# Steps of a routed expert kernel packed tighter, with a rearranged head and end

## The chip, the cores and the metric

The kernel runs on one core of one Trainium2 chip. The metric is the device time of one execution in microseconds (us), as the median of the runs; smaller is better.

## The reference

One layer of a decoder trunk for 512 prompt tokens and 8 sample tokens with the same weights, all in float32, width 1024: a modulated RMSNorm, a mixer (retention heads and causal pooling) with an output projection, a gated residual, a second modulated RMSNorm, then a mixture of experts, a gated residual and a last RMSNorm. The part that matters here is the mixture:

```python
scores = jax.nn.sigmoid(jnp.dot(t, w_router)); biased = scores + router_bias
# the best 4 of 8 groups by their two highest, then the top 8 experts of 64
wts = sel / jnp.sum(sel, axis=-1, keepdims=True) * ROUTE_SCALE
hg = jnp.einsum('td,edf->tef', t, w_eg); hu = jnp.einsum('td,edf->tef', t, w_eu)
a = jax.nn.silu(hg) * hu * gates[:, :, None]
routed = jnp.einsum('tef,efd->td', a, w_ed)
shared = jnp.dot(jax.nn.silu(jnp.dot(t, w_sg)) * jnp.dot(t, w_su), w_sd)
...
x = x + g2 * (routed + shared);  y = rmsnorm(x, norm_f)
```

Each of the 64 experts has gate and up weights of 1024 x 256 and down weights of 256 x 1024, 3 MB in all. Each of the 520 tokens goes to 8 experts, 4160 rows in all.

## The kernel before

The mixer and the second norm come first. Then the shared expert runs over five token tiles (four of 128 rows, one of 8), while the router's choice is made on VectorE, and then come the routed experts.

Routed work is cut into units of 32 rows, and a step is 128 rows, four units, of one to four lists. The experts are ranked by how many rows they have (`rank_table`, `erank`); experts 0 to 2 are fixed at the first three ranks, so their weights can be loaded before the ranking is known. `CAP` says how many units each rank gets (176 units), `plan()` writes the order of the steps, `ring()` gives each expert one of six weight slots, and what is over a rank's units goes to a loop at the end (`loop_trip`, two steps a trip, at least one trip, which also takes the four ranks from `LOOP_RANK` on). A step gathers its rows of h2 from DRAM by an indirect DMA, transposes them, multiplies by gate and up (L1169), goes through ScalarE and VectorE, multiplies by down (L1191), scales (L1902, L1903), and adds the rows to `moe_sums` in DRAM by an accumulating indirect DMA (L817). The gather of a step is issued by POOL (L805) two steps ahead. SP's queue holds the gate and up loads (L667), each waiting for the step that last used its slot; ScalarE's queue holds the down loads (L1576).

The six slots share memory with earlier data: slot 5 with x, slot 4 with the transposed h2, slot 2 with the shared expert's weights. Their first loads wait until these are read: `early` in SP's program lists three of them, after `erank`.

`moe_sums` has two halves of 520 rows: a step with two kinds of lists scatters some of its rows into the second half. The first half begins as x2 (the residual), the second as zeros; the shared expert's rows are added to the first half by accumulating DMAs (`add_shared`). At the end both halves are loaded, POOL adds them (L857), TensorE puts the sum into a bank with an identity product (`both_sums`, L1377) and adds the rows of the last step by a one-hot product (`last_rows`, L1385), ScalarE squares, VectorE finishes the last norm (L2180 to L2187), and SP stores. The tiles come in the order `END_ORDER = (0, 4, 1, 2, 3)`.

Of the kernel before, what the change touches and what calls it, by code (L numbers as in the profile page):

```python
# [12 lines left out]
ds = bass.ds  # L13
# [28 lines left out]
CAP = 3 * [4] + [7] + 2 * [6] + 4 * [5] + 7 * [4] + 12 * [3] + 26 * [2] + 9 * [1]  # L42
LOOP_RANK = 51


def plan():

    ones = list(range(55, 64))
    twos = list(range(29, LOOP_RANK))
    threes = list(range(17, 29))  # L50
# [5 lines left out]
    one_new += [[[(r, 0, 4)]] for r in range(10, 17)]  # L56
# [4 lines left out]
    steps = [[(r, 0, 4)] for r in range(FIXED)]  # L61
    i = j = 0
    while i < len(two_new) or j < len(one_new):
        if i < len(two_new) and (j == len(one_new) or i * len(one_new) <= j * len(two_new)):
            steps += two_new[i]
            i += 1
        else:
            steps += one_new[j]
            j += 1
# [7 lines left out]
FIRST_SLOTS = [0, 1, 3, 5, 2, 4]  # L77
# [23 lines left out]
LOOP_SLOT = sorted((q for q in LAST_USE if q != X_SLOT), key=lambda q: LAST_USE[q])[:4]  # L101
LOOP_FREE = [max(LAST_USE[q] for q in LOOP_SLOT[2 * j:2 * j + 2]) for j in range(2)]
# [146 lines left out]
def build(nc, I, O):  # L249
    ctx = ExitStack()  # L250
    with ctx:  # L251
# [36 lines left out]
        hb = view(hb_at, (2, D))  # L288
        M = place(4 * NTOK + 4 * (PAD + NTOK) + 4 * NTOK + 8 * NTOK)
# [59 lines left out]
        zeros = view(R0 + 6464, (D,))  # L349
# [29 lines left out]
        yin = view(W, (NT, D))  # L379
        yin2 = view(W + NT * D, (NT, D))  # L380
# [3 lines left out]
        assert not {0, 1} & set(LOOP_SLOT[2:])  # L384
# [162 lines left out]
        def _(sp):  # L547
# [92 lines left out]
            def store_h2(t):  # L640
                sp.wait_ge(s_h2, t + 1)
                sp.dma_start(h2_dram[t * P:t * P + ROWS[t], :], hb[0:ROWS[t], t % 2, :]).then_inc(s_h2st[t % 2], 16)
# [8 lines left out]
            sp.wait_ge(s_zst, 16 * 5)  # L651
# [28 lines left out]
            for n in range(2):  # L680
                load_gate_up(n, FIRST_SLOTS[n])
                load_down(n, FIRST_SLOTS[n])
                if n == 0:
                    store_h2(3)
            store_h2(4)
            sp.wait_ge(s_h2, NT)
            load_gate_up(2, FIRST_SLOTS[2])
            load_down(2, FIRST_SLOTS[2])
# [60 lines left out]
        def _(pool):  # L749
# [42 lines left out]
            pool.wait_ge(s_zst, 16 * 5)  # L792
# [29 lines left out]
            def add_shared(n):  # L822

                if n == 0:
                    pool.wait_ge(s_xst, 16 * NT)
# [5 lines left out]
            add_shared(0)  # L831
            add_shared(1)
            gather(0, 0)
            add_shared(2)
            gather(1, 1)
            add_shared(3)
# [24 lines left out]
        def _(pe):  # L861
# [258 lines left out]
            def h2_tile(t):  # L1120
# [4 lines left out]
                transposes(hb[0:R, t % 2, :], R, (4, 5), s_h2T)  # L1125
# [1091 lines left out]
```

## Time and profile before

| | before |
|---|---|
| median of 3 runs | 965.63 us (964.93 to 968.71) |
| the profiled execution, its own time | 964.5 us |
| its span in the trace | 962.7 us |
| TensorE busy | 882.2 us, 92% of the span |
| VectorE, ScalarE, POOL busy | 344.9, 200.8, 162.1 us |
| DMA | 302.19 MB, mean 314 GB/s |

The span is the time from the first to the last recorded instruction of one profiled execution; the time beside it was taken of the same execution from outside. Busy times can overlap, and a busy engine is not by that the one that sets the time: what an engine waited for, and how full the DMA engines were in a stretch, is read beside it.

### The profile page before, as it was taken

To read this page: it belongs to the slowest core of one execution; us is meant where nothing else is said; L and a number is where in the kernel's file an instruction comes from. 1 tells how busy PE (TensorE), PEld (TensorE's weight loads), DVE (VectorE), ACT (ScalarE), POOL (GpSimd) and SP (SyncE) were. 2 spreads that over 40 slices of the span, in tenths; PEclk is the share of its full clock that TensorE was granted. 3 is DMA by queue.
4 is the path that set the end of the run, shared out by engine and by line. 5 is a ranking of instruction groups with operands and counts; after the bars stand their busy time and mean duration, and the time that the engine had idled before them with its cause. 6 is when DMAs were issued, how large, how long until landed. Compare 5 with 4: busy or idle time off the path is not lost. (4 is left out here: it accounts for less than half of the span.)

```text
span 962.7 us, 13934 instructions
## 1 busy us (share of the span) xinstructions
PE 882.2 (92%) x4903; PEld 417.6 (43%) x4903; DVE 344.9 (36%) x1018; ACT 200.8 (21%) x371; POOL 162.1 (17%) x137
## 2 busy tenths in 40 slices
PE   4898999989999999999999989998998987989977
PEld 2576654554554444343433334333433433344432
DVE  2334235444456433533332322232322222333234
ACT  5100111110121022122222222222221211222223
POOL 0000190000000112222111221122211211211232
PEclk9699999989999999999999999999998999999999
DMA  9997621074369799899999999999999999999963
GB/s 332 352 327 285 170 90 67 5 272 147 130 248 351 202 357 369 322 382 394 381 383 389 383 406 385 392 387 385 397 392 381 397 395 389 407 391 384 391 206 134
DMA packets 70237, 302.19 MB, mean 314 GB/s; under 512 B 9949, under 2 KB 15405, under 8 KB 45062
## 3 DMA queue, kind: packets, MB, share of 16 engines
q1 hardware_dynamic: 48328, 206.51, 55.0%
q0 software_dynamic: 14064, 38.16, 15.3%
q10 hardware_dynamic: 7776, 56.63, 14.2%
q8 instruction: 40, 0.66, 0.3%
q14 instruction: 29, 0.24, 0.1%
HBM read 279.61 MB, written 34.70 MB: 326 GB/s over the span
## 5 line engine op out<-in xcount | busy, mean ns | idle before, releaser
L1169 PE MATMUL bank<-arena 128*32 128x512 f32 (+2 forms) x1616 | 353.9, 600 | 14.4 <-DMA arena<-in_w_exp_up 14.2
L1169 PEld LDWEIGHTS bank<-arena 128*32 128x32 f32 (+2 forms) x1616 | 118.3, 133 | 206.8 <-issue 203.1
L1191 PE MATMUL bank<-arena 128*32 128x512 f32 (+2 forms) x808 | 179.1, 604 | 4.1 <-ACT arena L1518 2.1
L817 POOL DMA_INDIRECT moe_sums<-arena x43 | 68.7, 1598 | 408.5 <-DVE arena L2108 337.4
L1191 PEld LDWEIGHTS bank<-arena 128*32 128x32 f32 (+2 forms) x808 | 59.3, 135 | 88.6 <-issue 84.4
L897 PE MATMUL bank<-arena 128*128 128x128 f32 (+1 forms) x440 | 63.5, 288 | 28.8 <-DMA arena<-h_rows,arena 19.3
L1531 ACT ACTIVATE arena<-arena 128x1024 f32<-128x1024 f32 x44 | 54.7, 1243 | 164.5 <-DVE arena L1903 162.5
L897 PEld LDWEIGHTS bank<-arena 128*128 128x128 f32 (+1 forms) x440 | 55.9, 195 | 64.2 <-DMA arena<-h_rows,arena 34.0
L1891 DVE TENSOR_TENSOR arena<-arena,bank 128x256 f32<-128x256 f32 x48 | 20.3, 423 | 174.2 <-ACT arena L1512 174.2
L1902 DVE TENSOR_TENSOR arena<-bank,arena 128x512 f32<-128x512 f32 x48 | 33.3, 693 | 96.3 <-issue 94.4
L943 PE MATMUL bank<-arena 128*128 128x260 f32 x256 | 59.7, 394 | 1.4 <-DVE arena L1685 1.4
L1538 ACT ACTIVATE arena<-bank 128x512 f32<-128x512 f32 x90 | 48.9, 596 | 49.0 <-PE bank L897 49.0
L2053 DVE TENSOR_TENSOR arena<-arena 128x320 bf16<-128x320 f32 (+4 forms) x77 | 43.4, 563 | 41.2 <-issue 41.2
L1116 PE MATMUL bank<-arena 128*128 128x512 f32 x128 | 57.9, 610 | 0.0
L965 PE MATMUL bank<-arena 128*128 128x512 f32 x128 | 57.5, 593 | 0.0
L805 POOL DMA_INDIRECT arena<-h_rows,arena x46 | 47.3, 1029 | 55.6 <-DVE arena L2086 47.3
L943 PEld LDWEIGHTS bank<-arena 128*128 128x128 f32 x256 | 49.4, 195 | 13.7 <-issue 4.0
L1512 ACT ACTIVATE arena<-bank 128x256 f32<-128x256 f32 x48 | 18.6, 387 | 174.0 <-PE bank L1169 174.0
L1518 ACT ACTIVATE arena<-bank 128x256 f32<-128x256 f32 (+1 forms) x49 | 18.7, 382 | 100.8 <-PE bank L1180 100.7
L1116 PEld LDWEIGHTS bank<-arena 128*128 128x128 f32 x128 | 24.7, 196 | 30.6 <-issue 30.6
L2085 DVE TENSOR_REDUCE arena<-bank 128x2 f32<-128x6 f32 x46 | 7.6, 164 | 77.5 <-PE bank L1278 76.8
L965 PEld LDWEIGHTS bank<-arena 128*128 128x128 f32 x128 | 23.4, 190 | 25.1 <-issue 24.9
(267 smaller groups left out, 633.0 us busy)
## 6 DMA issues: line engine op xcount, KB each, us to landing
arena<-in_w_exp_gate SPq DMA_DIRECT2D x64, 1024.0 KB, 17.9
arena<-in_w_exp_up SPq DMA_DIRECT2D x64, 1024.0 KB, 25.5
arena<-in_w_exp_down ACTq DMA_DIRECT2D x54, 1024.0 KB, 11.8
arena<-in_w_ada SPq DMA_DIRECT2D x12, 2048.0 KB, 12.4
arena<-in_w_exp_down SPq DMA_DIRECT2D x10, 1024.0 KB, 17.2
arena<-in_w_in SPq DMA_DIRECT2D x2, 2048.0 KB, 23.2
arena<-in_w_in SPq DMA_DIRECT2D x1, 4096.0 KB, 20.1
moe_sums<-arena POOLq DMA_DIRECT2D x8, 512.0 KB, 5.3
```

Of the source, the lines that this page charges most:

```text
L805: pool.indirect_dma_start(out=xg[:, par, :], out_offset=None, in_=h2_dram, in_offset=bass.IndirectOffsetOnAxis(ap=gidx[:, par:par + 1], ax ...
L817: pool.indirect_dma_start(out=sums, out_offset=bass.IndirectOffsetOnAxis(ap=sidx[:, par:par + 1], axis=0), in_=Y[:, (par + NT) % 2, :], in ...
L897: ins = pe.transpose(b[:, k % 4, :], sv[:, k, :], ident[0:rows, 0:rows])
L943: ins = mm(bank[GB[i % 4]][:, 0:HALF], w_gu[:, k, n * P:(n + 1) * P], hT[:, k, f * HALF:(f + 1) * HALF], start=(k == 0), stop=(k == KD - 1))
L965: ins = mm(bank[b + f][0:R, :], hT[:, k, tcols(t)], w_qkv[:, k, f * 512:(f + 1) * 512], start=(k == 0), stop=(k == KD - 1))
L1116: ins = mm(bank[b + f][0:R, :], catT[:, k, tcols(t)], w_out[:, k, f * 512:(f + 1) * 512], start=(k == 0), stop=(k == KD - 1))
L1169: ins = mm(out[c:c + m], xT[:, k, c:c + m], gu_w[q][:, :, k, :], start=(k == 0), stop=(k == KD - 1), tile_position=(0, c))
L1191: ins = mm(bank[2 + f][c:c + m, :], aT[:, par, k, c:c + m], dn_w[q][:, k, f * 512:(f + 1) * 512], start=(k == 0), stop=(k == 1), tile_posi ...
L1531: A(bcB, bcG, ACT.Identity, scale=kinds[:, par, 0:1], bias=kinds[:, par, 1:2]).then_inc(s_scale, 1)
L1538: ins = A(xgT[par][:, 4 * i:4 * i + 4, :], bv(4 + i, 4, P), ACT.Copy)
L1902: TT(Y[:, par, 0:512], bank[2][:, :], scale[:, 0:512], ALU.mult).then_inc(s_ya, 1)
L2053: c.do(TT(sel[par][:, :, at:at + m], order.unsqueeze(1).broadcast_to([P, NT, m]), posm[:, :, ds(e, 1)].broadcast_to([P, NT, m]), ALU.is_eq ...
```

## The change

- The fixed experts get 3 units instead of 4, and each of the first three steps also takes an expert of one unit. Two ranks fall from a larger size to a smaller one. The units are 168 instead of 176, and the listed steps 40 instead of 42; the loop's four ranks now begin at 49. The order of the slots' first loads changes with it.
- h2 and its transpose are laid out tile by tile, so that the gate, up and down parts of slot 4 lie over different tiles and are loaded one by one, as these are read.
- The shared rows are stored, not accumulated, into the second half of `moe_sums`; only 8 rows of it are zeroed.
- On VectorE the first shared rows and four gate operations move behind the rank table.
- At the end the one-hot products of all tiles come first; for three tiles (0, 4, 1) VectorE adds the sum of the halves to the bank, for the other two (2, 3) TensorE does.

```diff
-CAP = 3 * [4] + [7] + 2 * [6] + 4 * [5] + 7 * [4] + 12 * [3] + 26 * [2] + 9 * [1]
-LOOP_RANK = 51
+CAP = 3 * [3] + [7] + 2 * [6] + 4 * [5] + 6 * [4] + 11 * [3] + 26 * [2] + 11 * [1]
+LOOP_RANK = 49
...
+    steps = [[(r, 0, 3), (ones.pop(), 0, 1)] for r in range(FIXED)]
...
-    steps = [[(r, 0, 4)] for r in range(FIXED)]
...
-FIRST_SLOTS = [0, 1, 3, 5, 2, 4]
+FIRST_SLOTS = [0, 5, 1, 4, 3, 2]
...
+        h2T = [view(hT_at + t * D, (KD, P)) for t in range(4)] + [view(hT_at + 6 * D, (KD, NS))]
+        hb2 = view(hT_at + 4 * D, (2, D))
...
-            early = [expert(LOADS[n][0]) for n in (3, 4, 5)]
+            early = [expert(LOADS[n][0]) for n in (1, 3, 5)]
             sp.wait_ge(s_ssq2, NT)
             sp.wait_ge(s_xst, 16 * NT)
-            load_gate_up(early[0], FIRST_SLOTS[3])
-            load_down(early[0], FIRST_SLOTS[3])
-            sp.wait_ge(s_gm, NT)
-            load_gate_up(early[1], FIRST_SLOTS[4])
-            load_gate_up(early[2], FIRST_SLOTS[5])
+            load_gate_up(early[0], FIRST_SLOTS[1])
+            load_down(early[0], FIRST_SLOTS[1])
+            q = FIRST_SLOTS[3]
+            sp.wait_ge(s_gm, 2)
+            sp.dma_start(gu_w[q][:, 0].unsqueeze(1), eg[0][:, ds(early[1], 1)]).then_inc(s_guw[q], 16)
             sp.wait_ge(s_h2st[0], 48)
             sp.wait_ge(s_h2st[1], 32)
+            load_down(early[1], q)
+            sp.wait_ge(s_gm, 4)
+            sp.dma_start(gu_w[q][:, 1].unsqueeze(1), eg[1][:, ds(early[1], 1)]).then_inc(s_guw[q], 16)
+            sp.wait_ge(s_gm, NT)
+            load_gate_up(early[2], FIRST_SLOTS[5])
+            sp.wait_ge(s_dm, NT)
             load_down(early[2], FIRST_SLOTS[5])
-            sp.wait_ge(s_dm, NT)
-            load_down(early[1], FIRST_SLOTS[4])
...
-            for t in range(NT):
-                at = NTOK + t * P
-                pool.dma_start(sums[at:at + ROWS[t], :], zeros[0:ROWS[t], :]).then_inc(s_zst, 16)
+            pool.dma_start(sums[NTOK + SEQ:2 * NTOK, :], zeros).then_inc(s_zst, 16)
...
-                pool.dma_start(sums[n * P:n * P + P, :], Y[:, n % 2, :],
-                               accum_op=ALU.add).then_inc(s_ysh[n % 2], 16)
+                pool.dma_start(sums[NTOK + n * P:NTOK + n * P + P, :], Y[:, n % 2, :]).then_inc(s_ysh[n % 2], 16)
...
+                if w == 1:
+                    pool.wait_ge(s_xst, 16 * NT)
...
+            for i in range(NT):
+                last_rows(i)
+            for i in range(N_SUMMED, NT):
                 both_sums(i)
...
-            y_shared(0)
-
-            ch.link(TT(gates, scores, msk, ALU.mult))
-            ch.link(V.tensor_reduce(gsum[:, 0:NT], gates, AX_X, ALU.add))
-            ch.link(TS(gsum[:, 0:NT], gsum[:, 0:NT], 1e-30, None, ALU.max))
-            ch.link(V.reciprocal(gsum[:, 0:NT], gsum[:, 0:NT]))
             dve.wait_ge(s_posm, 1)
...
             rank_table()
-
+            y_shared(0)
...
+            def x3_rows(i):
+
+                t = END_ORDER[i]
+                R = ROWS[t]
+                dve.wait_ge(s_both, i + 1)
+                dve.wait_ge(s_added, i + 1)
+                for f, c in enumerate(halves):
+                    y = yin[0:R, t, c]
+                    ins = TT(y, y, bank[END_BANKS[i][f]][0:R, :], ALU.add)
+                    ch.do(ins) if f == 0 or t == 4 else ins.then_inc(s_x3, 1)
+                if t == 4:
+                    ch.settle()
+                    y = yin[0:R, t, :]
+                    ch.link(TT(y, y, g2_sample, ALU.mult))
+                    TT(y, y, x_sb[0:R, t, :], ALU.add).then_inc(s_x3, 1)
+
+            x3_rows(0)
             for i, t in enumerate(END_ORDER):
                 R = ROWS[t]
...
+                if i + 1 < N_SUMMED:
+                    x3_rows(i + 1)
```

## Rows read from the trace of the kernel before

**Rows 1.** Busy us, share of the span and instructions of each engine.

```profile
PE 882.2 (92%) x4903; PEld 417.6 (43%) x4903; DVE 344.9 (36%) x1018; ACT 200.8 (21%) x371; POOL 162.1 (17%) x137
```

**Rows 2.** TensorE's waits: line, what ended them, us in total, times, longest.

```profile
PE bank L897 <- DMA arena<-h_rows,arena: 19.3, 11, 2.6
PE bank L1169 <- DMA arena<-in_w_exp_up: 14.2, 5, 5.3
```

**Rows 3.** Stretches: length, busy us (x instructions), granted clock, DMA share, GB/s.

```profile
375.00:405.00 30.00, 28.52 (x226) 11.87 (x218) 15.37 (x48) 7.45 (x11) 6.96 (x5) 1.00 0.89 323
430.00:890.00 460.00, 426.40 (x2534) 173.75 (x2532) 135.88 (x486) 105.46 (x170) 87.54 (x69) 0.98 1.02 391
```

**Rows 4.** TensorE's timeline: start, us, line, operation, shape, idle before and releaser.

```profile
438.33 3.66 PE L1169 MATMUL bank<-arena 128*64 128x512 f32 x16
...
447.06 3.60 PE L1191 MATMUL bank<-arena 128*128 128x512 f32 x8
...
471.90 3.64 PE L1191 MATMUL bank<-arena 128*32 128x512 f32 x32
...
887.03 3.66 PE L1169 MATMUL bank<-arena 128*64 128x512 f32 x16 [0.33 <-DMA arena<-in_w_exp_up]
...
917.78 3.63 PE L1169 MATMUL bank<-arena 128*64 128x512 f32 x16
...
927.76 3.65 PE L1191 MATMUL bank<-arena 128*64 128x512 f32 x16 [0.73 <-issue]
```

**Rows 5.** DMA issued at 340.0, and at 889 to 892 us; last, us to landing.

```profile
arena<-in_w_exp_down SPq DMA_DIRECT2D x1, 1024.0 KB, 17.0
...
arena<-in_w_exp_up SPq DMA_DIRECT2D x2, 1024.0 KB, 23.1
```

**Rows 6.** Costliest groups: busy us, mean ns of one, idle before and its releaser.

```profile
L805 POOL DMA_INDIRECT arena<-h_rows,arena x46 | 47.3, 1029 | 55.6 <-DVE arena L2086 47.3
...
L1902 DVE TENSOR_TENSOR arena<-bank,arena 128x512 f32<-128x512 f32 x48 | 33.3, 693 | 96.3 <-issue 94.4
```

**Rows 7.** SP's timeline: when loads of expert weights were issued.

```profile
340.00 0.34 SPq L670 DMA_DIRECT2D arena<-in_w_exp_down  x1
...
350.69 0.33 SPq L670 DMA_DIRECT2D arena<-in_w_exp_down  x1
...
890.84 1.08 SPq L667 DMA_DIRECT2D arena<-in_w_exp_up  x1
```

**Rows 8.** Timeline at the rank table and the second shared down product.

```profile
309.03 0.32 PE L1245 MATMUL bank<-arena 128*64 128x64 bf16 x5
...
311.01 0.49 DVE L1970 SCALAR_TENSOR_TENSOR arena<-bank,arena 128x320 f32<-128x320 f32 x1
...
314.99 3.70 PE L1191 MATMUL bank<-arena 128*128 128x512 f32 x8 [0.47 <-ACT arena L1518]
```

**Rows 9.** Timeline of the end, 930 to 963 us.

```profile
934.00 11.55 POOL L857 TENSOR_TENSOR arena<-arena 128x1024 f32<-128x1024 f32 x5 [7.72 <-DMA arena<-moe_sums]
...
946.93 1.22 DVE L2178 TENSOR_TENSOR arena<-arena 8x1024 f32<-8x1024 f32 x1
...
953.99 0.15 DVE L2180 TENSOR_SCALAR arena<-arena 128x1 f32<-128x1 f32 x1 [0.36 <-ACT arena L1604]
...
954.76 1.41 DVE L2187 SCALAR_TENSOR_TENSOR arena<-bank,arena 128x512 f32<-128x512 f32 x2
...
958.20 1.41 DVE L2187 SCALAR_TENSOR_TENSOR arena<-bank,arena 128x512 f32<-128x512 f32 x2
```

**Rows 10.** A VectorE line (ns min/median/max, first and last start), POOL's timeline.

```profile
L1742 DVE TENSOR_TENSOR arena<-arena x4: 428/428/1166, 132.3 to 189.6; 128x256 f32<-128x256 f32 x4
...
131.81 5.38 POOL L769 TENSOR_TENSOR arena<-arena 128x527 f32<-128x527 f32 x4
```

**Rows 11.** TensorE's timeline at a wait for gathered rows.

```profile
710.58 1.23 PE L897 MATMUL bank<-arena 128*128 128x128 f32 x8 [2.35 <-DMA arena<-h_rows,arena]
711.61 5.26 PE L1191 MATMUL bank<-arena 128*128 128x512 f32 x8
```

More of the change, by code:

```diff
@@ L55, in plan @@
         one_new.append([[(r, 0, 4)], [(threes.pop(0), 0, 3), (r, 4, 1)]])
-    one_new += [[[(r, 0, 4)]] for r in range(10, 17)]
+    one_new += [[[(r, 0, 4)]] for r in range(10, 16)]
     one_new.insert(0, [[(3, 0, 4)], [(3, 4, 3), (ones.pop(), 0, 1)]])
@@ L101 @@
 LOOP_SLOT = sorted((q for q in LAST_USE if q != X_SLOT), key=lambda q: LAST_USE[q])[:4]
+SUM_SLOTS = [q for q in range(NSLOT) if q != X_SLOT and q not in LOOP_SLOT[2:]][:2]
 LOOP_FREE = [max(LAST_USE[q] for q in LOOP_SLOT[2 * j:2 * j + 2]) for j in range(2)]
@@ L348, in build @@
         S0 = view(W + 16384, (NS, 2, VD))
-        zeros = view(R0 + 6464, (D,))
+        zeros = view(R0 + 6464, (D,), rows=NS)
         nrm = view(W + 16384, (D,), rows=9)
@@ L378, in build @@
         squares_end = view(M + 5376, (D,))
-        yin = view(W, (NT, D))
-        yin2 = view(W + NT * D, (NT, D))
+        yin, yin2 = (view(slot_at[q], (NT, D)) for q in range(NSLOT) if q in SUM_SLOTS)
         normf = view(x_at, (D,))
@@ L383, in build @@
         END_BANKS = ((0, 1), (4, 5), (6, 7), (2, 3), (0, 1))
-        assert not {0, 1} & set(LOOP_SLOT[2:])
+        N_SUMMED = 3
         NHOT = 17 * U
@@ L1374, in both_sums @@
                 elif i == 4:
-                    pe.wait_ge(s_out, 1)
-                for f in range(2):
-                    mm(bank[END_BANKS[i][f]][0:R, :], ident[0:R, 0:R], yin[0:R, t, f * 512:(f + 1) * 512],
-                       start=True, stop=False)
-            def last_rows(i):
-                t = END_ORDER[i]
-                R = ROWS[t]
+                    pe.wait_ge(s_x3, 1)
                 for f in range(2):
                     ins = mm(bank[END_BANKS[i][f]][0:R, :], onehot[:, t * P:t * P + R], Y[:, 0, f * 512:(f + 1) * 512],
-                             start=False, stop=True)
-                ins.then_inc(s_added, 1)
+                             start=True, stop=(i < N_SUMMED))
+                if i < N_SUMMED:
+                    ins.then_inc(s_added, 1)
+            def both_sums(i):
+                t = END_ORDER[i]
+                pe.wait_ge(s_both, i + 1)
+                for f in range(2):
+                    ins = mm(bank[END_BANKS[i][f]][:, :], ident, yin[:, t, f * 512:(f + 1) * 512], start=False, stop=True)
+                ins.then_inc(s_added, 1)
+            pe.wait_ge(s_a, trips * 2 + (NT + N_ST))
+            pe.wait_ge(s_xTs, trips * 2 + (N_ST + 1))
+            pe.wait_ge(s_ya, trips * 2 + (NT + N_ST))
+            pe.wait_ge(s_yb, trips * 2 + (NT + N_ST))
+            pe.wait_ge(s_de, 1)
             for i in range(NT):
+                last_rows(i)
+            for i in range(N_SUMMED, NT):
                 both_sums(i)
-                if i == 0:
-                    pe.wait_ge(s_ya, trips * 2 + (NT + N_ST))
-                    pe.wait_ge(s_yb, trips * 2 + (NT + N_ST))
-                    pe.wait_ge(s_de, 1)
-                last_rows(i)
         @blk.scalar
@@ L2169, in _ @@
             dve.wait_ge(s_nf, 48)
+            halves = [slice(f * 512, (f + 1) * 512) for f in range(2)]
+            def x3_rows(i):
+                t = END_ORDER[i]
+                R = ROWS[t]
[11 more added lines that the diff above has]
+            x3_rows(0)
             for i, t in enumerate(END_ORDER):
                 R = ROWS[t]
-                halves = [slice(f * 512, (f + 1) * 512) for f in range(2)]
-                if t == 4:
-                    dve.wait_ge(s_added, i + 1)
-                    for f, c in enumerate(halves):
-                        ch.do(TT(yin2[0:R, t, c], bank[END_BANKS[i][f]][0:R, :], g2_sample[:, c], ALU.mult))
-                    ch.settle()
-                    TT(yin2[0:R, t, :], yin2[0:R, t, :], x_sb[0:R, t, :], ALU.add).then_inc(s_x3, 1)
+                if i + 1 < N_SUMMED:
+                    x3_rows(i + 1)
                 dve.wait_ge(s_ssq2, NT + i + 1)
```

86 lines of the change are left out of this document (43 added, 43 removed).

## The prediction

> **What bounds the kernel now.** I read the page's busy shares first: TensorE is at 92% [rows 1], and a reader could stop there and credit every removed matmul. The waits of TensorE say otherwise: it waited 14.2 us for expert weights and 19.3 us for gathered rows, both ended by DMA [rows 2]. The third view, the stretches, settles it: from 430 to 890 us the DMA engines' share is 1.02 at 391 GB/s [rows 3], so they have no free time. The timeline of TensorE gives the two paces. Where nothing waits, a step takes 12.42 us (447.06 to 471.90 over two steps); from step 8 (438.33) to step 41 (887.03) the 33 steps took 13.60 us each, all [rows 4]. TensorE could go faster than it does; the weights of 64 experts, 3 MB each, come no faster. Step 41's first product waited for its weights and started at 887.03, which is the point where the DMA stream hands over to the end: the last TensorE product of the loop began at 927.76 and took 3.65 us, so 931.4, or 44.4 us after 887.03 [rows 4]. In those 44.4 us DMA keeps just ahead: the last pair's up weights, issued at 890.8, landed 23.1 us later at 913.9 [rows 5, 7], and its first product began at 917.78 [rows 4].
>
> The span is 962.7; the profiled run took 964.5, and the median of the three runs, 965.6, lies 1.1 above that.
>
> **Steps (176 to 168 units).** 46 gathers [rows 6] are 2 ahead, 42 listed steps and 2 in one trip of the loop, so no expert overflowed its list. The new list has 40 and 2. TensorE alone would save 2 x 12.42 = 24.8 us. The weights stay 64 x 3 MB, and the rows gathered and scattered stay 4160 (8 for each of 520 tokens); two fewer gathers move no fewer rows. So if DMA sets the pace, the 24.8 us become waits, and what counts is when the stream of weights becomes full and whether it stays so.
>
> Before: after the three fixed experts, the fourth slot's load went out once the rank table was there, but those of the next two slots only after the last shared gate and up; the last of them, a down load issued at 340.00, landed 17.0 us later, at 357.0 [rows 5, 7]. From 350.7 on new loads queue behind that: 6.3 us of old work. And between 375 and 405 us the DMA share was only 0.89, that is 30 x 0.11 = 3.3 us idle, as three steps with one expert each free one slot at a time [rows 3].
>
> After: slots 0, 1 and 3 hold the fixed experts as before, slots 5, 4 and 2 the one-unit experts. Slot 4's gate may load once shared tiles 0 and 1 are through, its up after tiles 2 and 3, its down after the h2 stores, since h2 lies tile by tile; all of these come before the last shared product. Only slot 2 (the shared weights) still waits for the last one, just before 340.0, and its gate and up are 2 MB, 5.4 us at 391 GB/s: landed near 345. So at 350.7 [rows 7], when step 0's slots and slot 2's down come free, nothing old is in the queue: 6.3 us won. SP's new waits have only slot 4's and slot 2's own loads queued behind them. From then each of the first three steps frees two slots, 6 MB per 12.42 us where 391 GB/s carries 4.9, so there should be no idle at 375 to 405: 3.3 us won. Bounds of the two: 0 to 6.3 and 0 to 3.3, since a new gap of the same kind could open after step 4; I take both whole, as a queue of 6 MB or more stands behind each of steps 1 to 4.
>
> **Rank table first.** y_shared(0) and four gate operations leave the path to the rank table. The products that it needs end at 309.35 and the operation on them started at 311.01 [rows 8]; so the table comes 1.6 us earlier, less one wait: 1.0 us on TensorE's head, taken as 1.0 (bounds 0 to 1.6). y_shared(0) then lands near 313.9, and down(1), which waits for it, began at 314.99 [rows 8]: 1 us of cover; without it the 1.0 is gone. Behind it on POOL stands only the store of the shared rows and the first gather.
>
> **Shared rows and zeros.** The four accumulating DMAs of 512 KB become plain stores and the five zero stores one of 8 rows. The zeros went out early in the mixer, and the shared stores fall between the rank table and step 0, where loads wait for slots: nothing by themselves, 0 to 1.3 us at most (half a megabyte at 391 GB/s in the queue of rows 5), already inside the 6.3. POOL now waits for the stores of x2 at the first scatter, with that scatter and the next gathers behind it; those stores stand ahead of all early loads in SP's queue, so it waits for nothing.
>
> **Later last pair.** The last pair of the loop waits for the last listed step, not the last but one: its gate and up go out some 5 us later relative to the stream. The margin was 917.78 - 913.9 = 3.9 us [rows 4, 5]; so the loss is 0 to 2 us, I take 0.7.
>
> Sum up to the end of the loop: 6.3 + 3.3 + 1.0 - 0.7 = 9.9 us.
>
> **The end.** Now POOL adds the two sums (five adds in 11.55 us from 934.00), TensorE puts them into a bank by an identity and adds the one-hot rows, ten pairs of products, then ScalarE and VectorE finish the last tile: VectorE ends at 958.20 + 1.41 = 959.6 [rows 9]. After: the one-hot products go first, beside POOL's first add. A tile's two products are four passes of 3.60/8 us [rows 4], 1.8 us, twice that at the low clock; none is on the path, as POOL's sums come at 936.3, 938.6, 940.9, 943.2 and 945.6 (at the low clock tile 0's add would start a us later, and tile 4's still waits for POOL). VectorE then sets the order: tile 0 is added at 936.4 to 937.8 (two of 0.69 us [rows 6]); tile 4 from 938.6: two such and two of 1.22 over 8 rows, 3.9 us, to 942.5; the finish of a tile costs 2.2 us (953.99 to 956.17 [rows 9]), 2.1 where it is one instruction on 1024 columns. So 942.5, tile 0 finished 944.6, tile 1 added 946.0, tile 4 finished 948.1, tile 1 950.2, tile 2 952.4, tile 3 954.6. The fifth one-hot product waits for tile 0's add, with TensorE's two identity products behind it; it has until 943.2. The end comes 5.0 us before 959.6.
>
> Against it: VectorE's operations with two inputs in SBUF run beside POOL's adds until 945.6. The row shows it: the same 128x256 add took 428 ns alone and 1166 ns at 132.3, beside POOL's sums of 131.81 to 137.2 [rows 10]. Three such operations lie there: 0 to 3 x 0.74 = 2.2 us. I take 1.1, the middle, since the three are not wholly covered: 5.0 - 1.1 = 3.9 us (2.8 to 5.0). The Trainium skill (GPSIMD Engine Reference, section Key points) says that GpSimd and VectorE contend for SBUF when a VectorE instruction has two SBUF inputs; by that rule the end would win 2.8 and not 5.0, and the trace agrees with 428 against 1166 ns.
>
> Layout of h2: the same products. The first three steps have two lists in four tiles of 32 columns: 3.64 against 3.60 us a group [rows 4], 0.3 us in all, in TensorE's spare time if DMA sets the pace. VectorE makes two selections instead of one there, in its idle time.
>
> **Sum.** 964.5 - 9.9 - 3.9 = 950.7 by the profiled run, 951.8 by the median.
>
> **Rivals.** *TensorE decides after all*: DMA has room, and fewer steps count whole. 24.8 + 1.0 + 3.9 = 29.7 us, 936 us. For it: 92% busy, and waits for weights of only 14.2 us [rows 1, 2]. Against it: the share of 1.02, and 13.60 against 12.42 us a step. The Trainium skill (DMA: Bandwidth & Descriptors, Specifications) gives a fabric ceiling of 435 GB/s; by it 391 would be 90%, and this rival would hold. No row shows 435 held over a stage.
>
> *Only the end is won*: the stream is as full at 351 as before and a gap opens after step 4, where step 3 and 4 share one expert. 965.6 - 3.9 - 1.0 = 960.7, or 961.7 without the head.
>
> *Slower*: gathered rows. With the stream full from 351 on each gather lands later. A wait of 2.35 us at 710.58 was followed by a 5.26 us group that otherwise takes 3.60 [rows 4, 11]: 4.0 us per wait. TensorE without waits comes from step 8 at 437.3 to step 39 at 437.3 + 31 x 12.42 = 822; to lose over 4.8 us it must come there later than 895.7, so 19 such waits decide it; before, there were 11 in 44 steps [rows 2]. With 20: 822 + 80 = 902, 15 later than 887, less 3.9: 964.5 + 11.1 + 1.1 = 976.7.
>
> *The change doesn't do what it says*: an expert overflows the shorter list, the loop takes a second trip and four more loads come, 12.6 MB or 32 us: 964.5 - 13.8 + 32 = 983. The reference's routing of these inputs gives at most 61 rows of 64 and 29 of 32 in the tightest places and 49, 62, 66 of 96 for the fixed experts.
>
> **Chances.** Forecast 0.62 (its own range 948 to 959: the upper bounds of all four terms, 6.3 + 3.3 + 1.6 + 5.0, give 949.4 and the runs spread 1 us below their median; half of the 9.6 with the low end of the rest, 4.8 - 0.7 + 2.8, gives 958.7), TensorE decides 0.16, only the end 0.13, gathers 0.07, overflow 0.02. The range 938 to 962 leaves out half of the second and the last two, 0.17. Half a per cent, 4.8 us, is what a measurement can tell: under 960.8 lie the first two and a third of the third, 0.82; same 0.10; slower 0.08.
>
> **What would show it.** DMA share near 1.0 at 375 to 405 and no load issued by 341 still open at 351; TensorE's waits for weights up from 14.2 to 30 us or more, and a step pace near 14 us; the first product of step 39 near 877; VectorE's last operation near 23 us after the last product of the loop, 28.2 before. Wrong if waits for weights stay under 15 us with a step near 12.5 (then TensorE decides), or if the tile 4 adds take over 2 us each.

## The result, and the profile after

The changed kernel takes 959.12 us (median of 15 runs), the kernel before 964.93 us in the runs beside it: a ratio of 0.9938 (0.9921 to 0.9955), 0.6% faster. The forecast was 1.4%, 951.8 us. The profiled execution took 958.37 us, with a span of 956.5 us: 6.1 us less than the profiled execution before, where 13.8 were forecast.

Read first where the 7.7 us are missing. Four points of the TensorE and VectorE timelines cut the span: step 0's first product, the first product of the last listed step (step 41 before, step 39 after), the end of the loop's last product, and the end of VectorE's last operation. Before, they are 341.08, 887.03, 931.41 and 959.61 us [rows 4, 9]; the first of them is this row of the timeline of the kernel before.

```profile
341.08 3.60 PE L1169 MATMUL bank<-arena 128*128 128x512 f32 x8
```

After, TensorE's timeline (start, us, line, operation, shape, idle before and releaser):

```profile
314.68 3.67 PE L1194 MATMUL bank<-arena 128*128 128x512 f32 x8 [1.29 <-DVE arena L1905]
...
341.51 3.64 PE L1172 MATMUL bank<-arena 128*32 128x512 f32 x32
...
878.52 3.66 PE L1172 MATMUL bank<-arena 128*64 128x512 f32 x16 [0.97 <-DMA arena<-in_w_exp_up]
...
910.07 3.66 PE L1172 MATMUL bank<-arena 128*64 128x512 f32 x16 [0.60 <-DMA arena<-in_w_exp_up]
...
920.51 3.65 PE L1194 MATMUL bank<-arena 128*64 128x512 f32 x16 [1.16 <-issue]
```

| stretch | before | after | gain | forecast |
|---|---|---|---|---|
| start to step 0's first product | 341.1 | 341.5 | -0.4 | +1.0 |
| from there to step 41 / 39 | 545.95 | 537.01 | +8.9 | +9.6 |
| from there to the loop's end | 44.4 | 45.6 | -1.3 | -0.7 |
| from there to VectorE's end | 28.2 | 29.3 | -1.1 | +3.9 |

The loop did nearly what was forecast, the end did not. The timeline of the end shows why: one VectorE operation, the multiply of tile 4, took 6.66 us, and the add after it, of the same size, 1.22, as in the kernel before [rows 9].

```profile
928.30 11.57 POOL L860 TENSOR_TENSOR arena<-arena 128x1024 f32<-128x1024 f32 x5 [8.06 <-DMA arena<-moe_sums]
...
932.98 1.27 DVE L2181 TENSOR_TENSOR arena<-arena,bank 8x512 f32<-8x512 f32 x2 [0.97 <-POOL arena L860]
934.29 6.66 DVE L2186 TENSOR_TENSOR arena<-arena 8x1024 f32<-8x1024 f32 x1
940.99 1.22 DVE L2187 TENSOR_TENSOR arena<-arena 8x1024 f32<-8x1024 f32 x1
...
952.06 1.41 DVE L2204 SCALAR_TENSOR_TENSOR arena<-bank,arena 128x512 f32<-128x512 f32 x2
```

The multiply reads both inputs from SBUF. It ended at 940.95, 1.1 us after POOL's five adds (928.30 + 11.57 = 939.87): it stood still until they were over. POOL's adds also began later: 4.1 us after the loop's last product (920.51 + 3.65 = 924.16), where it was 2.6 us [rows 4, 9].

TensorE's waits (line, what ended them, us, times, longest), to be read beside [rows 2]: fewer steps, and more waiting for DMA, 43.6 us in all instead of 33.5.

```profile
PE bank L900 <- DMA arena<-h_rows,arena: 21.8, 15, 2.9
PE bank L1172 <- DMA arena<-in_w_exp_up: 21.8, 8, 6.3
```

The stretches (length, busy us of PE, PEld, DVE, ACT and POOL, granted TensorE clock as a part of full speed, mean busy share of the DMA engines, GB/s), to be read beside [rows 3]. From 375 to 405 us the share is 1.02 where it was 0.89; but from 345 to 355 there is a new hole.

```profile
345.00:350.00 5.00, 5.00 (x65) 2.31 (x61) 0.55 (x3) 0.57 (x2) 1.05 (x1) 1.00 0.49 170
350.00:355.00 5.00, 4.80 (x52) 1.44 (x50) 2.80 (x11) 3.00 (x5) 0.56 (x1) 1.00 0.53 177
...
375.00:405.00 30.00, 28.05 (x214) 11.07 (x206) 12.18 (x40) 6.32 (x11) 5.45 (x4) 1.00 1.02 399
430.00:890.00 460.00, 419.27 (x2466) 171.00 (x2459) 131.55 (x474) 102.56 (x166) 86.89 (x66) 0.97 1.02 389
```

SP's timeline shows where the hole comes from, beside [rows 7]: step 0's slots get their next loads at 352.50 to 354.88, behind a down load that waits for the last shared product.

```profile
338.57 0.38 SPq L669 DMA_DIRECT2D arena<-in_w_exp_up  x1
351.42 0.33 SPq L672 DMA_DIRECT2D arena<-in_w_exp_down  x1
352.50 0.33 SPq L669 DMA_DIRECT2D arena<-in_w_exp_gate  x1
...
354.50 0.38 SPq L669 DMA_DIRECT2D arena<-in_w_exp_up  x1
```

And the bytes: the stretches on either side of step 0's first product, before and then after.

```profile
300.00:341.08 41.08, 37.57 (x187) 17.77 (x187) 24.65 (x84) 3.88 (x10) 4.92 (x5) 1.00 0.76 243
...
341.08:887.03 545.95, 510.67 (x3076) 210.44 (x3075) 170.09 (x608) 126.42 (x206) 105.93 (x82) 0.98 1.01 386
```

```profile
300.00:341.51 41.51, 37.94 (x217) 17.81 (x215) 24.91 (x89) 3.87 (x10) 3.93 (x5) 1.00 0.81 317
...
341.51:878.52 537.01, 491.71 (x3143) 197.53 (x3142) 162.66 (x581) 120.11 (x196) 100.82 (x78) 0.97 1.01 387
```

Two stretches inside the second one, again before and then after:

```profile
341.08:375.00 33.92, 33.72 (x145) 16.44 (x147) 11.36 (x43) 8.54 (x16) 6.25 (x6) 1.00 1.02 394
...
405.00:430.00 25.00, 25.00 (x199) 9.59 (x195) 8.90 (x38) 6.21 (x10) 5.21 (x4) 1.00 1.01 364
```

```profile
341.51:375.00 33.49, 33.29 (x340) 12.49 (x343) 11.12 (x42) 8.53 (x16) 5.88 (x6) 1.00 0.85 329
...
405.00:430.00 25.00, 22.58 (x201) 8.18 (x197) 9.86 (x36) 5.80 (x10) 5.24 (x4) 0.93 1.02 396
```

From 300 us to step 0, 317 x 41.51 = 13.2 MB moved instead of 243 x 41.08 = 10.0. From there to step 39, 387 x 537.01 = 207.8 MB moved instead of 386 x 545.95 = 210.7 to step 41. So some 3 MB were brought forward, and 2.9 MB less to move are 7.5 us at 387 GB/s. The other 1.4 of the 8.9 us are a mean rate of 387 instead of 386 (an estimate, as the rates are rounded to 1 GB/s). Inside the loop the holes nearly cancel: 375 to 405 won (399 - 323) x 30 = 2.3 MB and 405 to 430 won (396 - 364) x 25 = 0.8, while the stretch up to 375 moved 394 x 33.92 - 329 x 33.49 = 2.3 MB less, as the share is near half from 345 to 355.

### The profile page after: what moved, and what is told of

The parts are those of the page before. It is cut to its first block and busy times, and to the rows that moved or that the text cites. A ratio compares the mean times of both kernels' runs of the same rounds, so it can differ in the third digit from the quotient of the medians.

```text
span 956.5 us, 14023 instructions
## 1 busy us (share of the span) xinstructions
PE 859.0 (90%) x4987; PEld 402.2 (42%) x4987; DVE 345.7 (36%) x998; ACT 193.9 (20%) x357; POOL 153.9 (16%) x129
## 5 line engine op out<-in xcount | busy, mean ns | idle before, releaser
L1172 PE MATMUL bank<-arena 128*32 128x512 f32 (+2 forms) x1680 | 342.7, 606 | 22.0 <-DMA arena<-in_w_exp_up 21.8
L1172 PEld LDWEIGHTS bank<-arena 128*32 128x32 f32 (+2 forms) x1680 | 111.1, 130 | 212.7 <-issue 207.3
L1194 PE MATMUL bank<-arena 128*32 128x512 f32 (+2 forms) x840 | 171.6, 601 | 5.3 <-DVE arena L1905 2.6
L821 POOL DMA_INDIRECT moe_sums<-arena x41 | 65.4, 1595 | 396.7 <-DVE arena L2109 355.4
L1194 PEld LDWEIGHTS bank<-arena 128*32 128x32 f32 (+2 forms) x840 | 55.7, 131 | 87.3 <-issue 82.1
L900 PE MATMUL bank<-arena 128*128 128x128 f32 (+1 forms) x424 | 61.9, 290 | 31.3 <-DMA arena<-h_rows,arena 21.8
L1533 ACT ACTIVATE arena<-arena 128x1024 f32<-128x1024 f32 x42 | 52.2, 1243 | 154.9 <-DVE arena L1905 154.1
L900 PEld LDWEIGHTS bank<-arena 128*128 128x128 f32 (+1 forms) x424 | 53.6, 195 | 66.8 <-DMA arena<-h_rows,arena 37.2
L1540 ACT ACTIVATE arena<-bank 128x512 f32<-128x512 f32 x86 | 46.7, 596 | 51.5 <-PE bank L900 51.5
## 6 DMA issues: line engine op xcount, KB each, us to landing
arena<-in_w_exp_gate SPq DMA_DIRECT2D x64, 1024.0 KB, 21.7
arena<-in_w_in SPq DMA_DIRECT2D x1, 4096.0 KB, 20.2
```

Of the source, the lines that this page charges most:

```text
L821: pool.indirect_dma_start(out=sums, out_offset=bass.IndirectOffsetOnAxis(ap=sidx[:, par:par + 1], axis=0), in_=Y[:, (par + NT) % 2, :], in ...
L900: ins = pe.transpose(b[:, k % 4, :], sv[:, k, :], ident[0:rows, 0:rows])
L1172: ins = mm(out[c:c + m], xT[:, k, c:c + m], gu_w[q][:, :, k, :], start=(k == 0), stop=(k == KD - 1), tile_position=(0, c))
L1194: ins = mm(bank[2 + f][c:c + m, :], aT[:, par, k, c:c + m], dn_w[q][:, k, f * 512:(f + 1) * 512], start=(k == 0), stop=(k == 1), tile_posi ...
L1533: A(bcB, bcG, ACT.Identity, scale=kinds[:, par, 0:1], bias=kinds[:, par, 1:2]).then_inc(s_scale, 1)
L1540: ins = A(xgT[par][:, 4 * i:4 * i + 4, :], bv(4 + i, 4, P), ACT.Copy)
```

## The experiments

All but the second start from the changed kernel. For the loop, the trace's 537.01 us from step 0's first product to step 39's is the sharper measure: eight executions with the same loop (the changed kernel, and the seven runs below that change only its end) gave 535.8 to 538.0, mean 537.1. Times beside each other come with the kernel before on the same chip, and the ratio is to that.

**The old end in the changed kernel.** Edit: the end of TensorE's, ScalarE's and VectorE's programs as before the change.

```diff
             for i in range(NT):
+                both_sums(i)
+                if i == 0:
...
                 last_rows(i)
-            for i in range(N_SUMMED, NT):
-                both_sums(i)
```

> The changed kernel with the end of the kernel before (POOL adds, TensorE takes the sum by an identity, ScalarE and VectorE read the banks); head and steps stay as changed. Theory A (the new end loses 1.1 us, because one VectorE add waited out POOL's adds; 29.3 us from the end of the loop's last product to VectorE's last operation against 28.2): the stretch goes back to 28.2, and the time is about 1 us below the changed kernel, near 958. Rival B (the new end does win some 4 us and something else lost them): the stretch gets longer than 29.3 and the time is near 963.

Measured: 958.68 us, ratio 0.992 (0.990 to 0.9939). From the loop's last product to VectorE's end 31.1 us, against 28.2 before. So the new loop lengthens the old end too: POOL's adds begin 4.3 us after the loop's last product, not 2.6. The last accumulating scatter goes out later against that product (at 915.96, 6.9 us ahead of 922.84; before, at 923.36, 8.05 us ahead of 931.41), and SP loads the sums only when it has landed. The new end gains 1.8 us on that, where 3.9 were forecast.

**The new end alone.** Edit: the kernel before, with the new end.

> The kernel before with the new end alone. Theory A: VectorE's add of two SBUF inputs on the 8-row tile takes 6 to 7 us here too, the end comes 29 to 30 us after the loop's last product, and the time is 1 us over the kernel before, near 966. Rival B: the end is 4 us shorter, near 961.

Measured: 965.67 us against 966.34, ratio 0.9993 (0.9977 to 1.001). The end took 28.0 us after the loop's last product, and the multiply 6.65. The new end as written is worth nothing in the old loop.

**The sums stay in the banks.** Edit: tile 4's multiply and add, and the sums of tiles 0 and 1, write back to PSUM, so no VectorE operation beside POOL's adds has two inputs in SBUF; ScalarE squares from the bank.

```diff
+                b = [bank[END_BANKS[i][f]][0:R, :] for f in range(2)]
                 for f, c in enumerate(halves):
-                    y = yin[0:R, t, c]
-                    ins = TT(y, y, bank[END_BANKS[i][f]][0:R, :], ALU.add)
+                    ins = TT(b[f], yin[0:R, t, c], b[f], ALU.add)
...
-                    ch.link(TT(y, y, g2_sample, ALU.mult))
-                    TT(y, y, x_sb[0:R, t, :], ALU.add).then_inc(s_x3, 1)
+                    for f, c in enumerate(halves):
+                        ch.do(TT(b[f], b[f], g2_sample[:, c], ALU.mult))
```

> The changed kernel with the sums of the three tiles left in the bank, so that no VectorE operation beside POOL's adds has two inputs in SBUF; ScalarE and the last norm read the bank. Theory A (the held add is what the end lost): no VectorE operation of the end over 1.5 us; VectorE's order then gives an end 25 us after the loop's last product, 4 us below the changed kernel, near 955. Rival C (the add was slow for its own operands or a late load, not for POOL): a slow operation stays in the same place and the time stays near 959.

Measured: 954.15 us, ratio 0.9873 (0.9854 to 0.9893). Timeline of its end:

```profile
926.45 11.58 POOL L860 TENSOR_TENSOR arena<-arena 128x1024 f32<-128x1024 f32 x5 [7.55 <-DMA arena<-moe_sums]
...
932.44 1.28 DVE L2185 TENSOR_TENSOR bank<-bank,arena 8x512 f32<-8x512 f32 x2
933.76 1.28 DVE L2188 TENSOR_TENSOR bank<-bank,arena 8x512 f32<-8x512 f32 x2
...
945.26 1.41 DVE L2203 SCALAR_TENSOR_TENSOR arena<-bank,arena 128x512 f32<-128x512 f32 x2
```

The same multiply, in two halves with one input in a bank, took 1.28 us for both in the midst of POOL's adds. That it is in halves is not tried by itself; [rows 10] shows a 128x256 add with two SBUF inputs that was held too. The loop's last product ended at 922.75, VectorE at 946.67: 23.9 us, where the forecast said near 23 and its sum came to 24.3. That is 5.4 us less than 29.3, of which 0.4 are POOL's, whose adds began 3.7 us after the product and not 4.1. From POOL's first add to VectorE's end it is 20.2 us instead of 25.2: the hold cost the end 5.0 us. The forecast's order without contention gave 954.6 - 934.0 = 20.6 us there, so what it said of the rest of the end held.

**POOL's third add waits for tile 4.**

```diff
+                if i == 2:
+                    pool.wait_ge(s_x3, 2)
```

> The changed kernel, but POOL's third add waits until VectorE has finished the adds of the 8-row tile. Theory A (POOL's running adds hold a VectorE operation with two SBUF inputs until they pause): the multiply on the 8-row tile takes 1.2 us instead of 6.7, and the next operation with two SBUF inputs, the last norm of tile 0, is the one held now, until POOL's last add ends: 6 to 7 us. Total 0 to 4 us over the changed kernel. Rival C: the multiply still takes 6.7 us.

Measured: 961.04 us in its one run, in which step 0 began at 346.6, 5 us later than in the changed kernel; the end took 27.2 us after the loop's last product. With POOL stopped, the multiply took 1.22 us. Then POOL's last three adds met three other VectorE operations with two SBUF inputs:

```profile
941.01 2.34 POOL L862 TENSOR_TENSOR arena<-arena 128x1024 f32<-128x1024 f32 x1 [3.89 <-DVE arena L2189]
941.62 2.82 DVE L2202 SCALAR_TENSOR_TENSOR arena<-arena 128x1024 f32<-128x1024 f32 x1
943.31 3.34 POOL L862 TENSOR_TENSOR arena<-arena 128x1024 f32<-128x1024 f32 x1
946.31 1.42 DVE L2202 SCALAR_TENSOR_TENSOR arena<-arena 8x1024 f32<-8x1024 f32 x1
946.60 3.33 POOL L862 TENSOR_TENSOR arena<-arena 128x1024 f32<-128x1024 f32 x1
948.41 2.60 DVE L2202 SCALAR_TENSOR_TENSOR arena<-arena 128x1024 f32<-128x1024 f32 x1
```

They took turns. The first VectorE operation waited for the running add (943.35) and ended 1.1 us later, at 944.44; the next add took 3.34 us instead of 2.34, as it waited that 1 us. Neither ran slower, each stood still for the other. The 8-row operation at 946.31 got in too, between the fourth add and the fifth: it ended at 947.73, 1.1 us after the fourth (946.65).

**The other form.** Tile 4's multiply and add as SCALAR_TENSOR_TENSOR with the scalar 1.0.

```diff
-                    ch.link(TT(y, y, g2_sample, ALU.mult))
+                    ch.link(STT(out=y, in0=y, scalar=1.0, in1=g2_sample, op0=ALU.mult, op1=ALU.mult))
```

> The changed kernel, but the multiply and the add of tile 4 (8x1024, two inputs in SBUF), written as TENSOR_TENSOR in the changed kernel, are written as SCALAR_TENSOR_TENSOR with the scalar 1.0; same work, same place. In the changed kernel the multiply took 6.66 us and ended as POOL's five adds did; with POOL's third add held back, the two-SBUF-input SCALAR_TENSOR_TENSOR operations that ran beside POOL's adds took 2.82 and 2.60 us instead of 1.28. Theory 'the operation's form decides': the multiply takes 1.3 to 3 us and the end shortens by 2 to 4 us. Rival 'any operation with two SBUF inputs in this place waits for POOL's adds': again 6 to 7 us, and 959.

Measured: 958.44 us, ratio 0.9922 (0.9891 to 0.9953); the hold stays. The form alone is not it.

```profile
934.37 6.65 DVE L2186 SCALAR_TENSOR_TENSOR arena<-arena 8x1024 f32<-8x1024 f32 x1
```

**Waits that are already satisfied,** ahead of POOL's fourth and fifth adds, and **another output tile** for the multiply.

```diff
+                if t in (2, 3):
+                    pool.wait_ge(s_x3, 1)
```

```diff
-                    ch.link(TT(y, y, g2_sample, ALU.mult))
+                    ch.link(TT(yin2[0:R, t, :], y, g2_sample, ALU.mult))
```

> The changed kernel, but POOL's fourth and fifth adds each stand behind one more wait that is already satisfied (for tile 0's sum, done some 2 us before tile 4's multiply begins). Theory 'POOL keeps the port through adds whose turn comes at once, and a wait instruction between them lets VectorE in': the multiply takes 2 to 3.5 us (the rest of the running add and 1.1 us of its own). Rival 'only a wait that really stops POOL lets it in': 6 to 7 us.

> The changed kernel, but tile 4's multiply writes to another tile than it reads, and the add after it reads that tile. In the run with POOL's third add held back the operations that got in after a single add wrote to another tile than they read. Theory 'working in place matters': the multiply takes 2 to 3.5 us. Rival 'it does not': 6 to 7 us.

Measured: 957.25 and 955.31 us, one run each; the multiply took 6.65 us in both. Neither alone is what lets VectorE in.

```profile
933.18 6.65 DVE L2188 TENSOR_TENSOR arena<-arena 8x1024 f32<-8x1024 f32 x1
```

```profile
931.21 6.65 DVE L2186 TENSOR_TENSOR arena<-arena 8x1024 f32<-8x1024 f32 x1
```

**POOL's fourth add waits for tile 4.**

```diff
+                if t == 2:
+                    pool.wait_ge(s_x3, 2)
```

> The changed kernel, but POOL's fourth add waits for tile 4's multiply and add. If the multiply needs no more than a stop of POOL, it gets in as the third add ends: 2 to 2.5 us for it, 1.2 us for the add, and tile 4's sum is there some 3.4 us earlier than in the changed kernel, while the last two adds end 2 to 3 us later; VectorE's last operation 1 to 3 us earlier after the loop's last product than 29.3. If the hold is not POOL's, the multiply still takes 6 us or more.

Measured: 956.3 us in one run; 26.2 us from the loop's last product (925.19) to VectorE's end.

```profile
929.14 6.96 POOL L862 TENSOR_TENSOR arena<-arena 128x1024 f32<-128x1024 f32 x3 [7.88 <-DMA arena<-moe_sums]
...
935.14 2.05 DVE L2188 TENSOR_TENSOR arena<-arena 8x1024 f32<-8x1024 f32 x1
...
938.52 5.63 POOL L862 TENSOR_TENSOR arena<-arena 128x1024 f32<-128x1024 f32 x2 [2.41 <-DVE arena L2189]
939.12 2.82 DVE L2202 SCALAR_TENSOR_TENSOR arena<-arena 128x1024 f32<-128x1024 f32 x1
```

The multiply asked at 935.14, as in the changed kernel in the midst of the third add, and ended 1.1 us after that add (936.10). A real stop of POOL lets it in. The operation at 939.12 then got in between the last two adds with no stop between them. So POOL does hand over between adds in some trains and not in others; what decides that stays open. The operations of L2202 that got in with no stop were all SCALAR_TENSOR_TENSOR into another tile, with a scalar read from a tile; form and output were changed one at a time above, both together were not tried.

**Half the columns of 16 down loads.** This kernel leaves out 8.4 MB of weights.

```diff
-                        act.dma_start(dn_w[q].unsqueeze(1), ed[:, ds(e, 1)]).then_inc(s_dnw[q], 16)
+                        n = 512 if 20 <= r <= 47 and r not in (24, 25, 26, 27, 28, 29, 30, 31, 32, 33, 34, 35) else D
+                        act.dma_start(dn_w[q][:, :, 0:n].unsqueeze(1), ed[:, ds(e, 1), :, 0:n]).then_inc(s_dnw[q], 16)
```

> The changed kernel, but the down loads of 16 of the 64 experts (ranks 20 to 23 and 36 to 47) bring only the first 512 of 1024 columns: 8.4 MB less of 302 MB, all else the same, so the instructions of every engine stay as they are (the down products of these experts use old data in half of their columns). Theory 'the stream of weights sets the pace': up to 8.4 MB / 389 GB/s = 21.5 us less where the products can follow; TensorE was idle 460.0 - 419.3 = 41 us between 430 and 890, so it can follow for most of it: 12 to 21 us less than the changed kernel, 938 to 947 us. Rival 'TensorE sets the pace, as it is busy 90%': within 2 us of 959.

Measured: 942.94 us, ratio 0.9759 (0.9727 to 0.9791), 16.2 us less than the changed kernel; from step 0's first product to step 39's it took 519.2 us (342.82 to 861.97), 18.0 less. Every engine has the same instructions, and the bytes are fewer: the stream sets the pace.

**Products twice.** The first block's gate and up products of 28 steps are issued twice.

```diff
+                if 6 <= w < 34:
+                    for c, m, q in lanes(w):
+                        mm(bv((par + NT) % 2, 2, EF)[c:c + m], xgT[par][:, 0, c:c + m], gu_w[q][:, :, 0, :],
+                           start=True, stop=True, tile_position=(0, c))
```

> The changed kernel, but in 28 of the 40 listed steps (6 to 33) the gate and up products of the first of eight blocks are issued twice, the first time into a bank that is overwritten: the output is unchanged, the loads are unchanged, and TensorE has 28 x 0.9 = 25 us more to do. Theory 'the stream of weights sets the pace': the products fill TensorE's waits, which were 21.8 us for weights and 21.8 us for gathered rows in the whole loop; 0 to 10 us more than the changed kernel. Rival 'TensorE sets the pace': 25 us more, 984 us.

Measured: 961.5 us, ratio 0.9953 (0.9922 to 0.9985): 2.4 us more than the changed kernel. In the trace TensorE is busy 513.26 us from step 0's first product to step 39's, 21.6 more than in the changed kernel, and the stretch took 541.05 us, 3.9 above the mean. TensorE's waits in it:

```profile
PE bank L1305 <- DMA arena<-in_w_exp_up: 13.3, 4, 5.9
PE bank L1172 <- DMA arena<-in_w_exp_up: 7.5, 2, 4.2
PE bank L900 <- DMA arena<-h_rows,arena: 3.0, 4, 1.2
```

The waits for gathered rows fell from 21.8 to 3.0 us; L1305 is the repeated product. TensorE, busy 92% of that stretch in the changed kernel, is not the bound, and the waits for gathered rows were slack.

**Step 0's loads first.**

```diff
-            sp.wait_ge(s_dm, NT)
-            load_down(early[2], FIRST_SLOTS[5])
...
+                if w == 0:
+                    sp.wait_ge(s_dm, NT)
+                    load_down(early[2], FIRST_SLOTS[5])
```

> The changed kernel, but SP's queue holds the gate and up loads of step 0's two slots ahead of the down load of slot 2, which waits for the last shared down product. In the changed kernel the DMA share was 0.49 and 0.53 from 345 to 355, and these four loads were issued at 352.50 to 354.50, behind that wait (the down load went out at 351.42), though step 0's gate and up products had ended at 349.28. Theory 'the stream was empty there and every us of it counts': the loads go out some 3 us earlier and the loop ends 2 to 3 us earlier: 956 to 957 us. Rival 'the idle there is hidden by later gaps or by TensorE': within 1 us of 959.

Measured: 956.49 us, ratio 0.9909 (0.9882 to 0.9935), which by itself can't be told from the changed kernel. Timelines of TensorE and SP:

```profile
347.01 3.64 PE L1173 MATMUL bank<-arena 128*32 128x512 f32 x32
...
354.98 0.33 SPq L669 DMA_DIRECT2D arena<-in_w_exp_gate  x1
...
357.49 0.42 SPq L672 DMA_DIRECT2D arena<-in_w_exp_down  x1
...
881.29 3.66 PE L1173 MATMUL bank<-arena 128*64 128x512 f32 x16 [0.93 <-DMA arena<-in_w_exp_up]
```

The first load goes out 8.0 us after step 0's first product instead of 11.0 (341.51 to 352.50), and 881.29 - 347.01 = 534.3 us, 2.8 below the mean of the unchanged loop and below all eight; the run with both edits, next, gave 534.3 too. A late step 0 does not do that by itself: the run with POOL's third add held back began step 0 at 346.6 and took 537.6. So 3.0 us less of the hole are 2.8 us less of the loop.

**Both edits.** Sums in the banks and step 0's loads first.

> Both edits together: the sums of tiles 0, 4 and 1 stay in the banks, as in the run before that gave 954.15, and step 0's loads go ahead of slot 2's down load. If the gains add, 2 to 3 us below 954.15, that is 951 to 952 us; if the order of the loads is worth nothing, 954.

Measured: 952.43 us, ratio 0.9864 (0.9836 to 0.9891). The fastest kernel of the study, 1.4% faster than before; its interval overlaps that of the sums in the banks alone (0.9854 to 0.9893).

**Slot 4 late.**

```diff
-            sp.wait_ge(s_gm, 2)
+            sp.wait_ge(s_gm, NT)
```

> The changed kernel, but slot 4's three loads all wait until the last shared gate and up products, so h2 tile by tile buys nothing: 2 MB (gate and down) move from before 335 us to about 338. Theory of the prediction, that no old load may be queued when step 0's slots come free: the stretch from step 0's first product to step 39's first product, 537.0 us in the changed kernel, grows by up to 2 to 5 us. Rival, that the idle of the DMA engines at 345 to 355 us takes these loads in: 537 within 0.5 us.

Measured: 959.01 us, ratio 0.9934 (0.9908 to 0.9961); 538.7 us to step 39, 1.6 above the mean and 0.7 above the highest. So h2 tile by tile is worth 0 to 2 us: the hole took most of the late loads in.

**y_shared(0) ahead of the rank table again.**

```diff
+            y_shared(0)
+
+            ch.link(TT(gates, scores, msk, ALU.mult))
...
             dve.wait_ge(s_posm, 1)
```

> The changed kernel, but y_shared(0) and the four gate operations stand ahead of the rank table again. Prediction's step: step 0's first product comes 1.0 us later in it. Rival, as the trace of the changed kernel suggests (its second shared down product waited 1.3 us for y_shared(0), and step 0's first product came at 341.51 against 341.08): no later, perhaps 0.4 us earlier, counted from the last router product to step 0's first product.

Measured: 959.23 us, ratio 0.9927 (0.9897 to 0.9956). From the products on the router's choice (308.06 in the changed kernel, L1243) to step 0's first product it took 34.4 us, 33.5 in the changed kernel, 32.8 before. One group of products there took 5.40 us instead of 3.70, but not all of the 1.70 us counts: behind it TensorE's transposes (318.85) would have waited for VectorE, until 317.93, anyway. So the slow group cost 0.9 us, and without it the head is 33.5 us, as in the changed kernel. The wait ahead of the second shared down product is 0.47 us instead of 1.29. The times can't tell the two kernels apart; by the traces the move is worth nothing, where 1.0 us was forecast.

**Shared rows accumulated, five zero stores.**

```diff
-                pool.dma_start(sums[NTOK + n * P:NTOK + n * P + P, :], Y[:, n % 2, :]).then_inc(s_ysh[n % 2], 16)
+                pool.dma_start(sums[n * P:n * P + P, :], Y[:, n % 2, :],
+                               accum_op=ALU.add).then_inc(s_ysh[n % 2], 16)
```

> The changed kernel, but the shared rows are accumulated into the first half of the sums and the second half is zeroed by five stores, as before the change. The prediction priced this part at nothing: 537.0 within 0.5 us from step 0's first product to step 39's, and the same end. Rival: the accumulating transfers are read and written, 2 MB more in the queue at 315 to 340 us, and delay the early loads: 1 to 5 us more before step 39.

Measured: 961.28 us, ratio 0.9952 (0.9923 to 0.998). 536.4 us in the loop, as in the changed kernel, but the head is longer, 35.3 us from the products on the router's choice to step 0's first instead of 33.5:

```profile
337.38 1.15 PE L905 MATMUL bank<-arena 128*128 128x128 f32 x8 [1.63 <-DMA arena<-h_rows,arena]
...
343.08 3.64 PE L1177 MATMUL bank<-arena 128*32 128x512 f32 x32
```

An accumulating transfer of 512 KB took 10.5 us to land (median), a plain one 4.4, and TensorE waited 1.63 us for the gather behind them. So in this trace, with early loads in the queue, the plain store is worth 1.9 us of the head, which the forecast had at nothing.

## Why the prediction was wrong

The step that failed is the end's "0 to 3 x 0.74 = 2.2 us. I take 1.1". That VectorE's operations with two SBUF inputs and POOL's adds get in each other's way held; the price was wrong. [Rows 10] has one operation that took 0.74 us more beside four of POOL's, and the forecast took that as a price per operation. Read as a wait, the row says something else: VectorE's operation began at 132.31 in POOL's first operation (131.81, 1.06 us by the median of its line) and ended at 133.48, after that one. It is a wait until POOL lets go, and its length is POOL's: 5.4 us for the multiply (6.66 against 1.22), behind the rest of one add and two more of 2.3 us each. The forecast's own mark of being wrong, tile 4's operations at over 2 us, came true for one of the two.

The Trainium skill (GPSIMD Engine Reference, section Key points) says that VectorE and GpSimd contend when a VectorE instruction has two SBUF inputs; the traces agree, 6.66 us against 1.28 with one input in a bank. The Trainium skill (SBUF — State Buffer, section SBUF: two separate sides) calls the port that the two share an exclusive lock, held for the whole instruction while the other blocks. The run with POOL's third add held back agrees (2.82 us, the rest of one add and 1.1); the changed kernel's multiply waited through two more adds, which is longer than that.

Step by step:

- *The stream* (6.3 + 3.3 us): 8.9 of 9.6 measured. That DMA sets the pace and that loads brought forward count held; the parts are otherwise, and that their sum came so near is in part luck. Some 3 MB loaded before step 0 are worth 7.5 us, not 6.3. The hole at 375 to 405 closed as forecast, but a new one opened at 345 to 355, so that the rate inside the loop gave 1.4 us, not 3.3. The forecast had the loads of step 0's slots go out at 350.7; they went at 352.5 to 354.9, behind slot 2's down load in SP's queue. "SP's new waits have only slot 4's and slot 2's own loads queued behind them" was wrong: step 0's were too.
- *Rank table first* (1.0 us): -0.4 in the head, and nothing by the run that takes it back. The second shared down product waited 1.29 us for y_shared(0), where it had waited 0.47 for ScalarE before [rows 8]. The forecast named that cover of 1 us, and it was too thin. The first steps' two lists cost the head as well: TensorE's products that select their rows are 20 a step instead of 5, and the two stretches with them (318.19 to 322.07 and 326.48 to 330.46; before, 318.53 to 322.10 and 326.48 to 330.15) are 0.3 us longer each, which no term held.
- *Shared rows* (nothing): worth some 2 us of head, given that the early loads crowd the queue.
- *Later last pair* (-0.7): -1.3; and the last scatter, closer to the loop's end, also put POOL's adds 1.5 us later, which no term held.
- *The end* (+3.9): -1.1. Of the 5.0 us missing, 1.5 are POOL's late start and 3.5 the hold: from POOL's first add to VectorE's end the forecast had 21.7 us (955.7 - 934.0), and it took 25.2. Without the hold the end took 23.9 us from the loop's last product, a gain of 4.3.

Together the misses are 1.4 + 0.7 + 0.6 + 5.0 = 7.7 us. Of the other marks, the first product of step 39 (878.5, near 877) and the pace (537.01 / 39 = 13.8 us a step, near 14) came out; the waits for weights rose to 21.8 us and not to 30. Of the rivals, *TensorE decides* is out by the two runs that changed bytes and products alone; *only the end is won* is the reverse of what happened; the gathers waited 15 times and were slack.

## What to carry to other kernels

Where POOL runs a train of operations (one behind the other without a stop), keep VectorE's work beside it to one SBUF input, with the other in PSUM. Price a conflict as a wait, up to the rest of POOL's train, and not as a slowdown per operation. When DMA sets the pace, look for the first stretch where its share falls and read the issuing queue for the wait that stands ahead of a load that could go: here one reordered load was worth 2.8 us of the loop, while products that kept TensorE busy 21.6 us longer cost it 3.9.

## What the runs showed of the hardware

- A VectorE operation of 1.22 us with two SBUF inputs took 6.65 to 6.66 us beside POOL's back-to-back adds in ten kernels, and 6.57 in one more (products twice), in two forms, in place or not; in two halves with one input in PSUM, 1.28 for both. Where POOL had been stopped by a semaphore just before, they took turns add by add.
- The head varies between executions of the same instructions: step 0's first product came between 340.4 and 348.4 us. After TensorE had waited about 3 us for weights (2.95 and 3.20, until 87.84 and 88.79), the granted clock of the next stretch differed, 1.00 in the changed kernel and 0.72 in the run with step 0's loads first, whose program is the same up to there:

```profile
88.00:100.00 12.00, 12.00 (x63) 9.15 (x56) 2.73 (x4) 0.78 (x2) 0.00 (x0) 1.00 0.50 175
```

```profile
88.00:100.00 12.00, 11.21 (x46) 6.91 (x47) 2.73 (x4) 0.39 (x1) 0.00 (x0) 0.72 0.51 173
```

The 16 products right behind that wait (L884 and L885) took 1.91 us in the first execution, with a granted clock of 1.00, the higher of the two levels (2.4 GHz), and 3.60 in the other, with 0.50, the lower (1.2 GHz). By the next such group, the second was 3.8 us behind (104.19 against 100.40), by step 0's first product 5.5. That is why the loop was compared from step 0's first product on.
